# Two convolution accumulators, and parts of four stages reordered, in a two-block kernel

### What is the reference?

```python
def first_block(x, c, ctx, c_ctx, w_ada, b_ada, ...):
    mx = (silu(c) @ w_ada + b_ada)                      # shifts, scales, gates of x
    sh1, sc1, ga1, sh2, sc2, ga2 = split(mx, 6)
    px = modulate(rmsnorm(x, g_norm1), sh1, sc1) @ w_in # the same for ctx, with c_ctx
    qk = silu(grid_conv(px[..., OFF_QK:OFF_V], w_conv, rows))
    g = px[..., OFF_G:OFF_BR] + b_gates
    h_m = bidir_mlstm(q, k, v, g, ctx_states)
    fu = fft2(u, axes=(1, 3), norm='ortho').real        # Fourier branch
    x = x + ga1 * branch_merge(px, h_m, w_fourier, w_mlstm, w_out)
    x = x + ga2 * expert_choice(modulate(rmsnorm(x, g_norm2), sh2, sc2), ...)
    return rmsnorm(x, g_final)

def conformer_conv(a, g, w_dw, b_dw, ln_g, ln_b, w_pw):
    h = causal_depthwise_conv(a * sigmoid(g), w_dw) + b_dw
    return silu(layer_norm(h, ln_g, ln_b)) @ w_pw

def hybrid_mixer(x, mem, w_in, ...):
    y_a, y_b, y_c, y_d, y_e = ...                       # y_c: pooling, y_d: conformer_conv
    h = concatenate([y_a, y_b, y_c, y_d, y_e]) * silu(gate)
    return h @ w_out
```

### Which lines change?

- The third group of rows is turned after the first two modulation products, the first modulation half is computed before these rows are copied out, and the gate products run in two halves of the channels, the first as soon as its four channel tiles are modulated.
- The convolution writes two accumulators in turn; the second lies in `memory`, which is free then.
- The first two Fourier folds stand ahead of the last ada part on VectorE, and their products ahead of the product with the last parts (`ga2`) on TensorE. The even and odd folds of a head now share one ring buffer, so that the first two heads need only the first buffer.
- In the last stage the pointwise product of half 0 moves from after c = 9 to before c = 12, the split of the next weights comes one c earlier, and the first output products wait for single gated tiles instead of all.

```diff
@@ -367,10 +367,12 @@
     gate_parts = lambda c: t.QT[:, SPANS.index((c, 512 if c else 256)), 0:512 if c else 256]
+    cacc = [t.cacc[:, :], t.memory[:, :, :, :].rearrange("p a b n -> p (a b n)")]
     kw = [m[:, :, :].rearrange("p a (b j) -> p (a b) j", b=2) for m in (t.K2T, t.V2)]
     as_heads = lambda bank: bank[:, :].rearrange("p (h j) -> p h j", h=NH)
     XL = lambda k, cols: t.XL_all[:, k, NCTX + cols.start:NCTX + cols.stop]
-    UE, UO = (t.FT[:, 2 * n:2 * n + 2, :].rearrange("p a (b n) -> p (a b) n", b=2) for n in range(2))
+    UE, UO = (t.FT[:, :, 512 * n:512 * n + 512] for n in range(2))
     TC, TS = (t.bhalf[n][:, 0:4 * QT_].rearrange("p (k n) -> p k n", k=4) for n in (4, 5))
@@ -648,11 +650,12 @@
             turn_params(i)
-        turn_group(2)
         pe.wait_ge(*at("columns", 0))
         for u in range(4):
+            if u == 2:
+                turn_group(2)
             b, free = take(("ada", u), ("ada_rows", u))
@@ -673,17 +676,21 @@
         pe.wait_ge(*at("wg_pad"))
-        pe.wait_ge(*at("xm_ctx", KD - 1))
-        pe.wait_ge(*at("xm_ac"))
-        pe.wait_ge(*at("xm_ve"))
-        for c, cols in SPANS:
-            b, free = take(("gate_parts", c), ("gate_parts", c))
-            pe.wait_ge(*free)
-            for n in range(2):
+        for n in range(2):
+            pe.wait_ge(*at("xm_ctx", 4 * n + 3))
+            pe.wait_ge(*at("xm_ac", (2, 5)[n]))
+            pe.wait_ge(*at("xm_ve", 4 * n + 3))
+            for c, cols in SPANS:
+                if n == 0:
+                    b, free = take(("gate_parts", c), ("gate_parts", c))
+                    pe.wait_ge(*free)
+                b = bank_of[("gate_parts", c)]
                 for g in range(4):
-                    k = 2 * g + n
+                    k = 4 * n + g
                     mm = pe.matmul(psum[b][32 * g:32 * g + 32, 0:cols], t.wg[:, k, :], t.XT[:, k, c:c + cols], start=n == 0, stop=n == 1, tile_position=(0, 32 * g))
-            mm.then_inc(*up("gate_parts_filled", c))
+                if n == 1:
+                    mm.then_inc(*up("gate_parts_filled", c))
@@ -844,14 +851,15 @@
         mm.then_inc(*up("mod2_filled"))
-        pe.wait_ge(*at("ada_part", 15))
-        for n in range(2):
-            b, free = take(("ga2", n), ("ga2", n))
-            pe.wait_ge(*free)
-            mm = pe.matmul(psum[b][:, :], t.ones[:, :], kw[n].rearrange("p h j -> p (h j)"), start=True, stop=True)
-            mm.then_inc(*up("ga2_filled", n))
         pe.wait_ge(*at("dft"))
         for pair in range(2):
+            if pair:
+                pe.wait_ge(*at("ada_part", 15))
+                for n in range(2):
+                    b, free = take(("ga2", n), ("ga2", n))
+                    pe.wait_ge(*free)
+                    mm = pe.matmul(psum[b][:, :], t.ones[:, :], kw[n].rearrange("p h j -> p (h j)"), start=True, stop=True)
+                    mm.then_inc(*up("ga2_filled", n))
             pe.wait_ge(*at("folded", 2 * pair + 1))
@@ -1236,15 +1244,13 @@
                         pe.matmul(psum[b][:, :], t.grp[:, tl, :], t.HT[:, 4 + tl, halves(hf)], start=True, stop=True).then_inc(*up("yc_filled", tl, hf))
-            if c == 14:
-                pointwise_step(1)
+            if c in (12, 14):
+                pointwise_step((c - 12) // 2)
             b2_product(n, t2, half, ("gsilu", tile, half))
             if c in (7, 10):
                 mean_step((c - 7) // 3)
             elif c in (8, 11):
                 variance_step((c - 8) // 3)
-            elif c == 9:
-                pointwise_step(0)
@@ -1263,9 +1269,13 @@
                     pe.wait_ge(*at("b2_lo", N_COLS + n))
-                    pe.wait_ge(*at("gl"))
+                if n == 0:
+                    pe.wait_ge(*at("gl", 2 * len(GATED) - 4 + j0 // 4))
                 for jj, bank in enumerate(taken):
                     for k in range(k0, k1):
+                        if jj == 0 and k == GATED[-1][2]:
+                            pe.wait_ge(*at("gl", 2 * len(GATED) - 2 + j0 // 4))
                         mm = out_product(bank, j0 + jj, k, wh[:, k - k0, :], wl[:, k - k0, :])
@@ -1358,10 +1368,10 @@
             if tile >= 4:
-                ac.activation(t.KT[:, h, NCTX:TA], t.cacc[:, :], ACT.Silu)
+                ac.activation(t.KT[:, h, NCTX:TA], cacc[tile % 2], ACT.Silu)
                 ac.activation(t.KT[:, h, 0:NCTX], t.cacc2[:, :], ACT.Silu).then_inc(*up("qk_silu", tile))
             else:
-                ac.activation(t.QT[:, h, :], t.cacc[:, :], ACT.Silu).then_inc(*up("qk_silu", tile))
+                ac.activation(t.QT[:, h, :], cacc[tile % 2], ACT.Silu).then_inc(*up("qk_silu", tile))
@@ -1794,14 +1804,12 @@
             ac.copy(t.GH[:, tile, halves(half)], tm[m]).then_inc(*up("gh", c))
-            if c % 4 == 1:
+            if c % 4 == 0:
                 split_b2(n + 1)
             if c in (7, 10):
                 square_step((c - 7) // 3)
             elif c in (8, 11):
                 silu_step((c - 8) // 3)
-            elif c == 9:
-                pointwise_step(0)
@@ -1856,9 +1864,6 @@
             ve.tensor_copy(dst[:, :], filled("params", i)[:, 0:n]).then_inc(*up("columns", i))
-        evacuate_group(2)
-        ve.wait_ge(*at("xt_ac"))
-        ve.wait_ge(*at("xt_ve"))
         ve.wait_ge(*at("columns", 3))
@@ -1874,6 +1879,10 @@
             settle(ve.scalar_tensor_tensor(scale, scale, 1.0, of_both(0), ALU.add, ALU.mult), "mod1", half)
+            if half == 0:
+                evacuate_group(2)
+                ve.wait_ge(*at("xt_ac"))
+                ve.wait_ge(*at("xt_ve"))
             for k in range(KD)[ks]:
@@ -1895,10 +1904,10 @@
             pad, cpad = t.grid[tile % 2][:, :].rearrange("p (r w) -> p r w", w=GRID_W + 2), t.gctx[tile % 2]
-            o = t.cacc[:, :].rearrange("p (r w) -> p r w", w=GRID_W)
+            o = cacc[tile % 2].rearrange("p (r w) -> p r w", w=GRID_W)
             ve.wait_ge(*at("pads", tile, 768))
-            if tile:
-                ve.wait_ge(*at("qk_silu", tile - 1))
+            if tile > 1:
+                ve.wait_ge(*at("qk_silu", tile - 2))
             for n in range(9):
@@ -1913,6 +1922,8 @@
                     if n == 0:
+                        if tile > 4:
+                            ve.wait_ge(*at("qk_silu", tile - 1))
                         ins = ve.tensor_scalar(t.cacc2[:, :], src, wc, None, ALU.mult)
@@ -2063,11 +2074,15 @@
-        for n in range(5, 16):
+        for n in range(5, 15):
             ada_part(n)
-        ve.memset(UO[:, :, 0:1], 0.0)
-        for gi in range(NH):
+        ve.memset(UO[:, 0:2, 0:1], 0.0)
+        for gi in range(2):
+            fold(gi)
+        ada_part(15)
+        ve.memset(UO[:, 2:4, 0:1], 0.0)
+        for gi in (2, 3):
             fold(gi)
@@ -2480,7 +2495,7 @@
                 ve.wait_ge(*at("yd", 1, 1))
-            if c % 4 == 2:
+            if c % 4 == 1:
                 split_b2(n + 1)
```

### Where does the old version spend its time?

One profiled execution on the slowest core, in us unless ns is written; L12 is line 12 of the kernel. 1 busy time (PEld: TensorE's weight loads), 2 busy tenths in 40 slices (PEclk: granted clock), 3 DMA queues, 4 the chain that ended last, 5 costly groups with the idle time before them and its releaser, 6 DMA issues.

```text
span 1942.6 us, 21983 instructions
## 1 busy us (share of the span) xinstructions
PE 1840.6 (95%) x8840; PEld 1503.8 (77%) x8840; DVE 1296.1 (67%) x1546; ACT 861.8 (44%) x1120; POOL 218.6 (11%) x107
## 2 busy tenths in 40 slices
PE   6989899999999999579999999999999999999998
PEld 4678798878888888468888878888867888866787
DVE  3798687873222253578898998989972657974245
ACT  5522243122111133637887878878743124234210
POOL 0100151000000000002133320312200000300003
PEclk8999999999999999889999999999999999999999
DMA  8210234630111142649999999999942110110502
GB/s 302 77 48 0 73 104 133 200 115 33 54 44 53 45 175 96 272 169 344 398 390 394 393 380 398 386 398 398 369 182 66 44 41 25 44 44 22 195 23 87
DMA packets 109096, 340.67 MB, mean 175 GB/s; under 512 B 9602, under 2 KB 54631, under 8 KB 84419
## 3 DMA queue, kind: packets, MB, share of 16 engines
q1 hardware_dynamic: 98434, 312.97, 42.4%
q0 software_dynamic: 4464, 16.25, 3.1%
q10 hardware_dynamic: 6096, 10.05, 1.4%
HBM read 314.31 MB, written 24.68 MB: 175 GB/s over the span
## 4 chain that ended last, share of the span: by engine, by line
PE 69%; DVE 19%; ACT 4%; DMA 4%; issue 3%; SPq 0%; DVEq 0%; ACTq 0%
PE banks L1032 6%; PE banks L1034 6%; PE banks L1033 6%; PE banks L1093 4%; PE banks L1094 4%; PE banks L1095 4%; DVE conv_acc L1908 4%; DVE expert_w_lo L2233 3%; PE banks L797 3%; PE banks L796 3%; PE banks L798 3%; DMA wslot<-in_experts 2%; PE banks L1252 2%; PE banks L1253 2%; DMA FT<-in_w_ada 2%
## 5 line engine op out<-in xcount | busy, mean ns | idle before, releaser
L2233 DVE TENSOR_TENSOR expert_w_lo<-wslot,expert_w_hi 128x2048 fp32r<-128x2048 f32 x192 | 431.3, 2288 | 16.7 <-ACT expert_w_hi L1571 16.6
L1571 ACT CAST expert_w_hi<-wslot 128x2048 fp32r<-128x2048 f32 x192 | 358.1, 1913 | 41.3 <-DMA wslot<-in_experts 41.0
L1032 PE MATMUL banks<-expert_w_hi,expert_xT_hi 128*128 128x512 f32 x512 | 201.7, 394 | 3.1 <-DVE expert_xT_lo L2238 3.1
L1034 PE MATMUL banks<-expert_w_hi,expert_xT_lo 128*128 128x512 f32 x512 | 200.2, 391 | 0.0
L1033 PE MATMUL banks<-expert_w_lo,expert_xT_hi 128*128 128x512 f32 x512 | 199.8, 390 | 0.0
L1093 PE MATMUL banks<-XFT_hi,block_w_hi 128*128 128x512 f32 x416 | 170.2, 409 | 5.0 <-DVE block_w_lo L2248 3.7
L1094 PE MATMUL banks<-XFT_lo,block_w_hi 128*128 128x512 f32 x416 | 165.3, 397 | 0.0
L1095 PE MATMUL banks<-XFT_hi,block_w_lo 128*128 128x512 f32 x416 | 165.3, 397 | 0.0
L2576 POOL DMA_INDIRECT x_rows<-expert_y,token_of_slot x15 | 103.6, 6906 | 245.4 <-DVE expert_y L2284 245.4
L796 PE MATMUL banks<-XT_hi,bslot_part 128*128 128x512 f32 x320 | 124.8, 390 | 0.0
L798 PE MATMUL banks<-XT_hi,bslot_part 128*128 128x512 f32 x320 | 124.5, 389 | 0.0
(11 more groups left out here) (475 smaller groups left out, 3743.7 us busy)
## 6 DMA issues: line engine op xcount, KB each, us to landing
wslot<-in_experts SPq DMA_DIRECT2D x192, 1024.0 KB, 10.2
FT<-in_w_ada SPq DMA_DIRECT2D x16, 1024.0 KB, 5.2
wslot<-in_w_in SPq DMA_DIRECT2D x14, 1024.0 KB, 5.0
wslot<-in_w_ada SPq DMA_DIRECT2D x3, 2048.0 KB, 15.6
ld<-ld_rows SPq DMA_DIRECT2D x20, 256.0 KB, 3.5
x_rows<-in_x SPq DMA_DIRECT2D x8, 512.0 KB, 8.0
wslot<-in_qk_tiles SPq DMA_DIRECT2D x8, 512.0 KB, 3.5
bslot<-in_branch_f SPq DMA_DIRECT2D x8, 512.0 KB, 3.5
```

The costliest lines, as they stand in the source:

```text
L1032: pe.matmul(bank[:, :], x_hi[:, kk, :], t.e_hi[r][:, k, :], start=kk == 0, stop=False)
L1034: mm = pe.matmul(bank[:, :], x_lo[:, kk, :], t.e_hi[r][:, k, :], start=False, stop=kk == KD - 1)
L1571: ac.copy(t.e_hi[r][:, :, :], e_raw[r]).then_inc(*up("e_hi", n))
L2233: ve.tensor_tensor(t.e_lo[r][:, :, :], e_raw[r], t.e_hi[r][:, :, :].bitcast(F32), ALU.subtract).then_inc(*up("e_lo", n))
```

### What were the times without the change?

| | |
|---|---|
| median of three runs | 1941.81 us (1939.12 to 1943.32) |
| the profiled execution, its own time | 1943.88 us |
| its span | 1942.6 us |
| TensorE busy | 1840.6 us (95%) |
| VectorE busy | 1296.1 us (67%) |
| ScalarE busy | 861.8 us (44%) |
| chain that ended last | TensorE 69%, VectorE 19%, ScalarE 4%, DMA 4% |
| granted clock of TensorE | 0.979 mean |

### What happened to the run time?

The kernel now needs 1.1% less time.

The changed kernel took 1920.65 us (median of four runs, 1917.96 to 1925.04) against 1942.38 us before: 21.7 us less, a ratio of 0.9893 with a 95% interval of 0.9871 to 0.9916. The profiled execution took 1921.78 us, its span is 1920.5 us.

A forecast was written before the change was run, and what follows sets the result against it. TensorE was taken to set the pace, each of four stretches worth at most its wait: 4.8 + 5.0 + 2.7 + 9.6 = 22.1 us, less 1.3 us, so 1941.8 - 20.8 = 1921 us, range 1914 to 1931.

The forecast's parts named there:

- Convolutions, 5.0 us forecast: Convolutions: a second accumulator ends VectorE's 5.3 us of Silu waits; TensorE gains its 4.5 us wait plus half a microsecond.
- Start, 4.8 us forecast: Kernel start: modulation products fill a 1.75 us wait for turned rows, half the gate products run inside another: 1.8 + 3.0 us.
- Fourier part, 2.7 us forecast: Fourier part: products of the first pair fill TensorE's 2.7 us wait for the last part of the ada sums.
- Last stage, 9.6 us forecast: End: earlier split, later pointwise product and finer wait take nearly all of three TensorE waits, 3.7, 3.0 and 2.9 us.
- The strongest way to the other side: ScalarE and VectorE, reached earlier, make TensorE wait as long at the next hand-over; about 1 us stays, 1941 us; same 0.04.
- The 1.3 us taken off for new waits: Whole kernel: 1.3 us deducted from the 22.1 us sum for small waits that show up behind the old ones.

### Why was the prediction right?

The forecast was 1921 us in 1914 to 1931; the kernel took 1920.65. The main cause was read rightly: TensorE stood still for VectorE and ScalarE at a few hand-overs, and the change took most of those waits away without adding work. The clearest single case is the convolutions, where one accumulator put back made the stretch behind it 5.8 us longer. But the forecast held that each place is worth at most its wait, and that was wrong: a wait also cost the slow clock behind it. That the sum came out to within 1 us is partly luck, as its terms missed in both directions.

- **Where the time went.** The two traces differ by 22.1 us: 6.0 at the start, 6.3 in the convolutions and the scan's first steps, 2.5 in the Fourier part, 5.9 in the last stage, and 1.4 in stretches that the change hardly touches, which no step had forecast and which are within the spread of single executions. The forecast had 4.8, 5.0, 2.7 and 9.6, less 1.3.
- **Convolutions, 5.0 us forecast: the mechanism held, the term was too small.** The second accumulator removed all 5.3 us of VectorE's waits for Silu, and TensorE's wait for the last values fell from 4.5 to 0.9 us. That wait had cost more than itself: behind it the granted clock was 0.50 for 6 us. With the wait of the old kernel filled by products that nobody reads, the clock stayed at 1.00 and the stretch behind it took 20.8 us instead of 23.5, 2.7 us less. With one accumulator alone put back, the stretch from the first value product to the scan outputs grew by 5.8 us and the kernel took 1929.7 us, 9.0 more than the changed one; what else is in these 9.0 us stays open. The forecast counted waits and left out the clock.
- **Start, 4.8 us forecast: near in size, shown only in part.** The forecast was 1.8 us for a wait for turned rows and 3.0 us for half of the gate products. With the start alone undone the kernel took 1924.3 us, 3.7 us more, and the intervals overlap. The first query product began on the mean of five traces at 54.9 us, and of three with the old start at 59.5 us: 4.6 us, but the old start alone gave 57.4 to 60.7 us. The gate half is shown: behind the last modulated tile the gate products took 3.77 us in the changed kernel (2.4 to 4.5 in five traces) and 6.11 with the start undone, 2.3 us more. The 1.8 us are not: with the start undone their wait was back, and the last modulated tile still came at 51.4 us, against 50.9 to 52.7 with the changed start. The later tile of the kernel before (54.9 and 54.3 us in two traces) went with a granted clock of 0.74 and 0.76 over 24:45 us where all others had 0.92, for a reason that stays open.
- **Fourier part, 2.7 us forecast: true of the profile, not shown of the kernel.** TensorE's 2.7 us wait came with a last transfer for which VectorE waited 2.9 us. In the three traces with the old order VectorE waited 2.9, 0 and 2.3 us for that transfer, and TensorE 2.7, 0.4 and 1.0 us for the part. The stretch with no such transfer wait lasted 174.8 us, less than the 175.7 of the changed kernel. In the new order a wait of 0.8 to 1.1 us appeared at the next hand-over. With this part alone undone the kernel took 1922.7 us, which the intervals don't tell from 1920.65, and the stretch 176.5 us. On the means of three and five traces 0.9 us are left. The step took the size of a wait in one execution for a fixed cost.
- **Last stage, 9.6 us forecast: the failed step.** It counted three waits (3.7 us for the low part of the next weights, 3.0 for the Silu ahead of the pointwise product, 2.9 for the last gated rows) as independent and got 5.9 us. All three vanished, but a wait of 4.2 us for the last tap of the depthwise convolution appeared, and behind it the clock was at 0.50 again: four mean products took 3.75 us, and 1.88 once they stood one product later. VectorE was the chain up to that tap, so the earlier split only brought TensorE sooner to the next hand-over; and it put a further split of 2.28 us ahead of the tap. With the split alone put back, the 3.7 us wait returned, the 4.2 us one went, and the kernel took 1921.3 us: with the mean where it was, the early split was worth nothing that these runs can tell. With the mean one product later and the early split kept, both waits and the slow clock went, the kernel took 1916.1 us, and the stage was 12.3 us shorter than before. That is more than the 9.6 us of the waits, as in the kernel before the granted clock was 0.59 and 0.61 over the 4 us behind two of them.
- **The strongest way to the other side** (other engines, reached earlier, hold TensorE at the next hand-over) was real, but small outside the last stage. There it took 4.2 us and the slow clock behind it. At the start it showed as 1.0 us for a weight transfer, in the Fourier part as 1.1 us.
- **The 1.3 us taken off for new waits** were too little by themselves, with 4.2 us in the last stage alone; the clock that was left out and the 1.4 us that nothing had forecast made up for it.

The Trainium skill, page "TensorE: Matmul & The Clock Gate", section "What's actually happening", says that TensorE's clock is gated between 1.2 and 2.4 GHz by how busy the engine has been. By that rule, removing a wait also removes a slow stretch behind it, and the traces agree: granted 0.50, which is 1.2 GHz, behind the 4.5 us and the 4.2 us waits, and 1.00 with the first filled or the second removed. Not every wait had one: behind the 3.0 us wait of the last stage of the kernel before the granted clock was 1.00.

### What carries over to other kernels?

Price a wait of TensorE, where it sets the pace, with what stands behind it: read the granted clock of the windows after the wait and add what the slow products lose. Before adding up several waits of one stage, follow the engine that was waited for to the next hand-over; where that engine is the chain between two of them, removing the first wait only lengthens the second, unless TensorE gets other work between the two. An operation moved forward in a queue also delays all that it passes. A wait for a transfer in a single profile is a sample: look for it in more than one other trace before it enters the sum as a fixed cost.

### What did the runs show of the hardware?

A wait of 4.5 us in the convolutions cost TensorE a further 2.7 us of half-speed clock, and 19 products with no use at all, put into the wait, won the 2.7 us back in the trace. The time of the whole kernel fell by 3.3 us on the medians, with an interval of the ratio (0.9976 to 1.0003) that still takes in no change. After the 0.9 us wait at the same place in the changed kernel the clock did not fall (granted 1.00 over 206:212 us). In the first 60 us of the kernel the time of the same work differed between executions of the same start: the same 32 transposes took 3.69 us in the changed kernel's trace (granted clock 1.00 over 34:39 us) and 5.36 us in that with the mean one product later (0.72 over 34:40 us), from 34.49 us on in both.
